# Last quarter of each expert's down matrix multiplied in plain float32 from its landing slot

### What does this kernel compute?

```python
def expert_block(args):
    xb, e = args
    return (jax.nn.silu(xb @ w_gate[e]) * (xb @ w_up[e])) @ w_down[e]
```

### What was edited?

The hidden rows are multiplied with the first three quarters of the down matrix as before. For the last quarter neither factor is split: ACT copies the turned hidden rows as they are to `hid_last`, and PE does one plain float32 matmul for each half of the output columns, reading the weights in their landing slot. So ACT and DVE convert half as much of each down matrix's second slot, and that slot is reloaded only after the matmuls of down.

```diff
-        hid_hi, hid_lo = s.sb("hid_hi", [P, KF, N], F32R), s.sb("hid_lo", [P, KF, N], F32R)
+        KS = KF - 1
+        hid_hi, hid_lo, hid_last = s.sb("hid_hi", [P, KS, N], F32R), s.sb("hid_lo", [P, KS, N], F32R), s.sb("hid_last", [P, N])
...
+        def split_rows(part, half):
+
+            rows = half_rows(part, half)
+            return slice(rows.start, min(rows.stop, KS)) if part == "d" else rows
+
+        def split_part(part, e, half):
+
+            rows = split_rows(part, half)
+            return staged(part, e, half)[:, 0:rows.stop - rows.start, :]
...
                 reach(sp, lo_done[was], 2 * of + part_of + 1)
+                if was == "d" and part_of:
+                    sp.wait_ge(d_done, of + 1)
                 sp.dma_start(staged(part, e, half), weight_view(a, part, e, half)).then_inc(w_in[i % RING], 16)
...
             sp.wait_ge(lo_done["d"], 2 * NE - 2)
+            sp.wait_ge(d_done, NE - 1)
...
-                    nc.scalar.activation(his[part][:, half_rows(part, half), :], staged(part, e, half), ACT.Copy).then_inc(hi_done[part], 1)
+                    nc.scalar.activation(his[part][:, split_rows(part, half), :], split_part(part, e, half), ACT.Copy).then_inc(hi_done[part], 1)
...
                 reach(act, h_turned, e + 1)
-                nc.scalar.activation(hid_hi[:, :, :], p_h[:, :, :], ACT.Copy).then_inc(h_hi_done, 1)
+                nc.scalar.activation(hid_last[:, :], p_h[:, KS, :], ACT.Copy).then_inc(h_last_done, 1)
+                nc.scalar.activation(hid_hi[:, :, :], p_h[:, 0:KS, :], ACT.Copy).then_inc(h_hi_done, 1)
...
-                    rows = half_rows(part, half)
+                    rows = split_rows(part, half)
                     reach(dve, hi_done[part], 2 * e + half + 1)
-                    V.tensor_tensor(los[part][:, rows, :], staged(part, e, half), his[part][:, rows, :].bitcast(F32),
+                    V.tensor_tensor(los[part][:, rows, :], split_part(part, e, half), his[part][:, rows, :].bitcast(F32),
                                     ALU.subtract).then_inc(lo_done[part], 1)
...
-                V.tensor_tensor(hid_lo[:, :, :], p_h[:, :, :], hid_hi[:, :, :].bitcast(F32), ALU.subtract).then_inc(h_lo_done, 1)
+                V.tensor_tensor(hid_lo[:, :, :], p_h[:, 0:KS, :], hid_hi[:, :, :].bitcast(F32), ALU.subtract).then_inc(h_lo_done, 1)
...
                     reach(pe, h_lo_done, e)
+                    reach(pe, h_last_done, e)
...
                 for c in range(0, D, HALF):
-                    for f in range(KF):
+                    for f in range(KS):
                         if c == 0 and f % (KF // 2) == 0:
                             reach(pe, lo_done["d"], 2 * e + f // (KF // 2) + 1)
-                        m = split_matmul(nc, p_y[0:N, c:c + HALF], (hid_hi[:, f, :], hid_lo[:, f, :]),
-                                         (d_hi[:, f, c:c + HALF], d_lo[:, f, c:c + HALF]), f == 0, f == KF - 1)
+                        split_matmul(nc, p_y[0:N, c:c + HALF], (hid_hi[:, f, :], hid_lo[:, f, :]),
+                                     (d_hi[:, f, c:c + HALF], d_lo[:, f, c:c + HALF]), f == 0, False)
+                    reach(pe, h_last_done, e + 1)
+                    m = nc.tensor.matmul(p_y[0:N, c:c + HALF], hid_last[:, :], staged("d", e, 1)[:, KS - KF // 2, c:c + HALF],
+                                         start=False, stop=True)
                 m.then_inc(d_done, 1)
```

More of the change, by code:

```diff
@@ L1867, in experts @@
         h_turned, h_hi_done, h_lo_done, y_kept = s.sem("h_turned"), s.sem("h_hi_done"), s.sem("h_lo_done"), s.sem("y_kept")
-        listed, combined = s.sem("listed"), s.sem("combined")
+        listed, combined, h_last_done = s.sem("listed"), s.sem("combined"), s.sem("h_last_done")
         views = (a["w_e_gate"][0].rearrange("e (k p) f -> p e k f", p=P),
```

### What did one profiled run look like?

How to read it: one execution, slowest core, us unless ns; L and a number is a source line. 1 busy time by engine, 2 the same in 40 slices (tenths; PEclk the granted TensorE clock), 3 DMA queues, 4 the chain that set the end, 5 groups by cost and what they waited for, 6 DMA issues and landing times. The chain is left out here.

```text
span 1806.2 us, 26024 instructions
## 1 busy us (share of the span) xinstructions
PE 1597.9 (88%) x10704; PEld 1400.9 (78%) x10704; DVE 1279.7 (71%) x1516; ACT 938.3 (52%) x1145; POOL 297.7 (16%) x173
## 2 busy tenths in 40 slices
PE   3679999999989999998898995599999999999940
PEld 2459988998989999997897784488888888888830
DVE  2535277537668677685765446789999999999948
ACT  2624224522544536362202211588888888888833
POOL 0110000100100201012000000134533232323110
PEclk9789999999999999999899997699999999999975
DMA  9822101310121202024344334699999999999975
GB/s 349 318 50 60 50 25 37 112 35 16 37 89 37 77 25 87 26 63 149 105 161 162 139 122 168 229 347 371 376 378 382 376 378 366 374 371 375 384 261 194
DMA packets 186563, 345.98 MB, mean 192 GB/s; under 512 B 16034, under 2 KB 71946, under 8 KB 185356
## 3 DMA queue, kind: packets, MB, share of 16 engines
q1 hardware_dynamic: 170524, 312.37, 48.8%
q0 software_dynamic: 9824, 17.88, 2.7%
q10 hardware_dynamic: 6096, 14.04, 2.0%
HBM read 316.15 MB, written 43.83 MB: 199 GB/s over the span
## 5 line engine op out<-in xcount | busy, mean ns | idle before, releaser
L140 PE MATMUL x_psum_proj<-h_hi,x_w_hi 128*128 128x364 f32 (+1 forms) x1120 | 380.9, 340 | 9.2 <-ACT x_x L796 6.1
L141 PE MATMUL x_psum_proj<-h_lo,x_w_hi 128*128 128x364 f32 (+1 forms) x1120 | 369.4, 330 | 0.0
L142 PE MATMUL x_psum_proj<-h_hi,x_w_lo 128*128 128x364 f32 (+1 forms) x1120 | 369.2, 330 | 0.0
L140 PEld LDWEIGHTS x_psum_proj<-h_hi,x_w_hi 128*128 128x128 f32 x1120 | 211.9, 189 | 17.6 <-ACT x_x L796 7.3
L141 PEld LDWEIGHTS x_psum_proj<-h_lo,x_w_hi 128*128 128x128 f32 x1120 | 212.0, 189 | 2.4
L142 PEld LDWEIGHTS x_psum_proj<-h_hi,x_w_lo 128*128 128x128 f32 x1120 | 211.7, 189 | 0.0
L572 POOL CAST x_w_hi<-x_w 128x1024 fp32r<-128x1024 f32 x44 | 73.4, 1668 | 636.2 <-PE x_psum_proj L142 633.8
L1966 POOL DMA_INDIRECT scratch_y<-e_y,all_tbl x32 | 87.2, 2725 | 382.2 <-ACT e_y L2070 369.5
L1186 DVE TENSOR_REDUCE x_sc<-x_diag 64x64 f32<-64x448 f32 x136 | 126.6, 931 | 1.1
L140 PE MATMUL e_psum_g<-e_g_hi,e_x_hi 128*128 128x512 f32 x256 | 105.3, 411 | 16.5 <-DVE e_x_lo L2198 16.5
L1211 DVE TENSOR_TENSOR x_w_lo<-x_w,x_w_hi 128x1024 fp32r<-128x1024 f32 x52 | 64.2, 1236 | 71.9 <-POOL x_w_hi L572 71.8
(11 more groups left out here) (340 smaller groups left out, 3723.5 us busy)
## 6 DMA issues: line engine op xcount, KB each, us to landing
mg_ring_hi<-in_w_e_gate SPq DMA_DIRECT2D x34, 1024.0 KB, 12.9
mg_ring_lo<-in_w_e_down SPq DMA_DIRECT2D x34, 1024.0 KB, 13.6
mg_ring_hi<-in_w_e_up SPq DMA_DIRECT2D x32, 1024.0 KB, 11.0
mg_ring_lo<-in_w_e_up SPq DMA_DIRECT2D x32, 1024.0 KB, 12.2
mg_ring_lo<-in_w_e_gate SPq DMA_DIRECT2D x30, 1024.0 KB, 12.9
mg_ring_hi<-in_w_e_down SPq DMA_DIRECT2D x30, 1024.0 KB, 12.8
c_w<-in_w_ada SPq DMA_DIRECT2D x12, 2048.0 KB, 14.9
x_w<-in_w_in SPq DMA_DIRECT2D x44, 512.0 KB, 3.9
```

The costliest lines, as they stand in the source:

```text
L140: nc.tensor.matmul(out, lhs[0], rhs[0], start=start, stop=False)
L141: nc.tensor.matmul(out, lhs[0], rhs[1], start=False, stop=False)
L142: return nc.tensor.matmul(out, lhs[1], rhs[0], start=False, stop=stop)
```

### How fast was the old version?

| what | value |
|---|---|
| time, median of 3 runs | 1809.84 us (1809.22 to 1810.98) |
| profiled execution | 1807.98 us, span 1806.2 us |
| busy, share of the span: PE, DVE, ACT | 88%, 71%, 52% |
| DMA, 1300 to 1400 us: share, rate | 1.02, 380 GB/s |

### What happened to the run time?

New time over old: 1.0053, so slower.

The changed kernel takes 1818.49 us (median of 8 runs, 1815.09 to 1825.69) beside 1809.61 us for the kernel before in the same rounds. The ratio is 1.0053, 95% interval 1.0042 to 1.0064: slower by half a per cent, some 9 us. The profiled execution has a span of 1816.4 us.

The account below looks back on a forecast made before the run. The prediction took PE to bound each expert at 18.08 us instead of DVE at 18.13. About -1.5 us from the period, +3 for the held slot and +0.5 for the last down gave about +2: 1812 us, range 1805 to 1823.

Parts of the forecast that it names:

- DVE no longer sets the pace and PE does, at 18.08 us an expert: Expert stage: DVE sheds about 1.1 us an expert, PE regains its 0.41 us wait; PE's own period becomes 18.08 us.
- Two plain float32 matmuls at 0.86 us replace six fp32r ones at 0.227: PE, each expert: six fp32r matmuls go, 1.36 us; two plain float32 ones come, 1.72 us.
- Bubbles between the two kinds of matmul, up to 6 us: PE passing between matmul kinds: a bubble could cost up to 0.1 us twice an expert, +6 us at most.
- The period falls, so 31 experts give 1.5 us back: Expert stage: period falls from 18.13 to 18.08 us, about -1.5 us over 31 experts.
- The held slot costs 0 to 5 us, put at 3: Down's landing slot: reload and loads behind wait some 8 us longer, DMA engines run dry early; +0 to +5 us, put 3.
- The last down adds 0.5 us: Last down multiplication, on the path to the kernel's end: adds 0.5 us.
- likeliest case of 1812 us: Whole kernel: the terms sum to about +2 us, so 1812 us is expected.
- Slower: Whole kernel: the changed kernel takes longer than the one before, by more than 0.2%; chance 0.39.
- no change: Whole kernel: time within 0.2% of the kernel before; chance 0.42.

### Why the time rose by 9 us and not by 2

The main cause is the held slot: the second landing slot of each down matrix is reloaded only after the matmuls of down. What it takes away is the lead that the weight loads have over their use. Put alone into the kernel before, with no plain matmul, the hold took it to 1817.9 us, a ratio of 1.0053 and the same as that of the whole change; in the first six experts alone it took 1819.5 us, in the last twelve alone (ten holds) 1809.8, where the kernel before took 1809.5. So the cost is not one of each hold. It is lost once, early in the stage, where few loads are queued: the load of the second half of a gate matrix waits for down, two up loads stand behind it, and the DMA engines are empty for some 7 us from 1184 us on, where they had been for 2 to 3. The stage has no spare DMA time to win that back. The windows view of 1300 to 1700 us (busy us by engine, then PEclk, DMA share and GB/s) of the kernel before and of the changed one:

```profile
1300.00:1700.00 400.00, 396.16 (x1854) 325.68 (x1853) 375.14 (x244) 345.56 (x288) 128.94 (x51) 1.00 1.02 375
...
1300.00:1700.00 400.00, 396.82 (x1783) 312.51 (x1782) 347.45 (x240) 326.85 (x306) 104.65 (x50) 1.00 1.02 373
```

The DMA engines are busy all of it in both. At 373 GB/s and 18.48 us an expert the changed kernel moves 6.9 MB for each, and a period of 18.13 us would need 380 GB/s; even the kernel before had only 375 and lived on its lead. The slack of the loads (the time from a load's landing to its use), 10.3 us at expert 3 and 0.1 us at expert 30 in the kernel before, was 3.0 and then, from expert 6 on, nothing. From there the period was that of the loads, 18.48 us for 18.13 over the last 21 periods: +7.3 us of the stage's +7.9. The slack lost by expert 3 does not give the whole of it in each kernel: with the hold alone it was 6.2 us there and the stage grew by 9.9, and what makes up the rest is not shown. With a sixth less weight bytes to load, and the hold and the plain matmuls left in, the time was 1808.3 us, ratio 0.9999.

Point by point:

- *DVE no longer sets the pace and PE does, at 18.08 us an expert.* Right early in the stage, and in the changed kernel there alone: in the third to seventh period it was 18.07 to 18.08 us with PE busy all of it. The quarter taken from DVE was 1.18 us (17.00 to 15.82).
- *Two plain float32 matmuls at 0.86 us replace six fp32r ones at 0.227.* Right: 0.86 us by the starts around one, scaled before from 0.61 us at 364 columns. The Trainium skill, "FP8 and Floating Point Precision", section "Matmul Precision", gives true float32 as four passes through the array. Four passes at the 0.227 us of one fp32r matmul would be 0.91 us, an estimate from that page and this trace; the trace is near it, at 0.86.
- *Bubbles between the two kinds of matmul, up to 6 us.* None came: PE had no gap in the period shown.
- *The period falls, so 31 experts give 1.5 us back.* This held for five periods and for nothing after. A faster DVE and PE had nothing to be faster with: at the 371 to 375 GB/s that all kernels with full loads averaged from 1300 to 1700 us, 6.9 MB an expert take 18.4 to 18.6 us. With the last quarter copied out by ACT, so that the slot was free early, the time was still 1812.4 us and the late periods 18.32 on average.
- *The held slot costs 0 to 5 us, put at 3.* This is the term that was sized too small. Its mechanism was the right one, DMA engines that run dry in the first experts and late waits for weights, but its size was 9 us (the hold alone: ratio 1.0053 of 1809 us). Two numbers were taken too small. The held load was put some 8 us later; the issue of the two gate loads, the second of them the held one, stretched from 2.57 to 13.93 us, 11.4 more. And the lead that was left was not counted: the growth of the time from issue to landing from 7 to 17 us, which the trace of the kernel before shows, says that the kernel before lived on a lead that shrank to the end, so that what is lost of it early (7.3 us by expert 3) is missing at the end.
- *The last down adds 0.5 us.* From the last copy of x to the end the changed kernel took 96.9 us, before 96.6: within the spread between executions.

The time lies within the forecast range of 1805 to 1823 us, 6.5 us above the likeliest case of 1812 us. That the range held it is in part luck: the hold cost 9 us where at most 5 was allowed for, and the range reached that far only through the 6 us kept for bubbles that did not come. Slower was given 0.39, less than no change at 0.42.

The Trainium skill, "DMA: Bandwidth & Descriptors", section "Bandwidth", puts the HBM limit of one core near 358 GB/s. This case's traces show 371 to 375 GB/s over 400 us, so the measured rate is what counts here; by either number the stage, at 380 GB/s needed, had nothing to spare.

What stays open: why loads in the kernel whose last quarter was copied out took longer to land than before from early on. By expert 6 its second up half comes to use 0.9 us sooner after the stage's first copy of x than in the kernel before, as its third period was 18.08 us and not 19.10, but the load lands 1.6 us later. That second part no run explains.

### What carries over to other kernels?

Where the DMA engines are busy all the time but nobody waits for them, look at whether the time from issue to landing grows along the stage. If it does, the kernel is spending a lead, and anything that leaves the DMA engines empty early, such as a landing slot held longer in a queue that issues in order, comes back in the total, while here the same hold late in the stage cost nothing that could be measured. Reading an operand straight from its landing slot saves a copy of the compute engines and pays with the life of the slot: count it against the slack of the loads behind it, not of that load alone.

### What did the runs show of the hardware?

- The issue of a 1 MB load takes SyncE 0.37 us where few loads are queued, and some 3 us where many are. Of the changed kernel's timeline, 1400 to 1500 us (start us, us, two issues to a row):

```profile
1451.54 6.70 SPq L1933 DMA_DIRECT2D mg_ring_hi<-in_w_e_down  x2
1458.28 6.07 SPq L1933 DMA_DIRECT2D mg_ring_hi<-in_w_e_gate  x2
```

  Here SyncE issues back to back, about 3 us each, near the 2.8 us that 1 MB takes at 373 GB/s. In the kernel before such a pair took 2.57 us early in the stage, 2.2 of it between the two, and 5.88 us at 1648 us. So a long issue goes with many loads on their way; that these cause it is not shown apart.
- The 16 parts of a load do not land together. The Trainium skill, "DMA: Bandwidth & Descriptors", section "Why a DMA increments its semaphore by 16 and not by 1", says that the DMA engines finish independently and only the full count means that all has landed. The landing times agree: in the kernel before the first part of the second up load landed 5.4 us after the issue and the last 7.7 us at expert 3, and 8.6 and 17.9 us at expert 30. The growing wait is mostly that of the slowest part: the last one comes 10.2 us later, the first 3.2.
